# Turning the old state and the prompt keys of an mLSTM head at other places in the stream

## What was changed

The four transposes of the old state leave `scores` and stand between the two output gate projections of the head (groups 8 and 9), and VectorE's copy of the result stands between the two LRU tiles. The keys of the four prompt blocks are turned right behind each block's scores, into NM instead of MS, with a semaphore of their own (`keys_turned`); the keys of the continuing request alone still go through MS. `scores` so waits for NM to be free, which `numerators` did before. A head has 14 uses of MS instead of 16, and all counts follow. One semaphore counts the five final row blocks in place of five.

```diff
-    MS_HEAD, MS_PRE = 16, 14
+    MS_HEAD, MS_PRE = 14, 14
...
                     if c == 0:
                         project(hd, 8)
+                        old_state(hd)
                         project(hd, 9)
...
-            def scores(hd):
+            def old_state(hd):
 
                 pe.wait_ge(c0_in, hd * 32 + 32)
                 b = ms_use(0, hd)
...
                 filled(last)
+
+            def turned_keys(b, j):
+                for ct in range(CT):
+                    last = pe.transpose(b[0:rows_of[j], (j % 2) * HD + ct * P:(j % 2) * HD + (ct + 1) * P], k[:, ct, keys_of(j)], ident)
+                return last
+
+            def scores(hd):
+
                 pe.wait_ge(silu_done, hd * 4 + 6)
+                pe.wait_ge(nm_free, hd + 1)
                 for j in range(J):
                     b = ms_use(1 + j, hd)
...
                     filled(last)
-                for m in range(3):
-                    b = ms_use(6 + m, hd)
-                    for j in range(2 * m, min(2 * m + 2, J)):
-                        for ct in range(CT):
-                            last = pe.transpose(b[0:rows_of[j], (j % 2) * HD + ct * P:(j % 2) * HD + (ct + 1) * P], k[:, ct, keys_of(j)], ident)
-                    filled(last)
+                    if j < JP:
+                        turned_keys(NM[:, j // 2, :], j).then_inc(keys_turned, 1)
+                filled(turned_keys(ms_use(6, hd), JP))
...
             def numerators(hd):
...
                 samples(CT)
-                pe.wait_ge(nm_free, hd + 1)
...
                 lru(hd, 0)
+                emptied(dve.tensor_copy(line(c0t), misc(hd, 0)))
                 lru(hd, 1)
 
             def probabilities(hd):
 
-                emptied(dve.tensor_copy(line(c0t), misc(hd, 0)))
...
                     n = rows_of[j]
-                    b = misc(hd, 6 + j // 2)
+                    if j < JP:
+                        dve.wait_ge(keys_turned, hd * JP + (j + 1))
+                        b = NM[:, j // 2, :]
+                    else:
+                        b = misc(hd, 6)
                     ins = ts(kw[0:n, j, :], b[0:n, (j % 2) * HD:(j % 2) * HD + HD], gcol[0:n, j, ds(hd + H, 1)], None, ALU.mult)
-                    emptied(ins) if j % 2 or j == JP else st.do(ins)
+                    emptied(ins) if j == JP else st.do(ins)
```

More of the change, by code:

```diff
@@ L402, in hawk_mlstm_hmoe_kernel @@
         branch_hi, last_states, rows_copied = sem("branch_hi"), sem("last_states"), sem("rows_copied")
-        bound_kept = sem("bound_kept")
+        bound_kept, keys_turned = sem("bound_kept"), sem("keys_turned")
         kept_full, kept_read = sem("kept_full"), sem("kept_read")
@@ L426, in hawk_mlstm_hmoe_kernel @@
             sem(n) for n in ("sum_ready", "sum_squares", "fin_root", "fin_out"))
-        fin_ready = [sem(f"fin_ready{j}") for j in range(J)]
+        fin_ready = sem("fin_ready")
         rows_of = [P] * JP + [LS]
@@ L433, in hawk_mlstm_hmoe_kernel @@
         HALF = D // 2
-        V_HEAD = 62
+        V_HEAD = 64
         FIN_SETS = (range(0, 3), range(3, J))
@@ L543, in keep_rows, with store_state @@
                 sp.dma_start(kept_dram[ds(hd, 1)].rearrange("a p (w n) -> p (a w) n", w=2), prompt_vk).then_inc(head_out, 16)
-            def store_state(hd, evicted=14):
+            def store_state(hd, evicted=12):
                 await_step(sp, ms_free, hd * MS_HEAD + (MS_PRE + 2 + evicted))
@@ L613, in _ @@
             sp.wait_ge(pj_free, NPJ + 2)
-            sp.wait_ge(ms_free, (H - 1) * MS_HEAD + (MS_PRE + 2 + 9))
+            sp.wait_ge(ms_free, (H - 1) * MS_HEAD + (MS_PRE + 2 + 7))
             sp.wait_ge(head_out, (H - 1) * 64 + 64)
@@ L698, in _ @@
                 j = ORDER[u]
-                sp.wait_ge(fin_ready[j], 1)
+                sp.wait_ge(fin_ready, FIN_ORDER.index(u) + 1)
                 dst = y_prompt[0, P * j:P * (j + 1), :] if j < JP else y_sample[0]
@@ L704, in _ @@
                 cols = slice(half * HALF, half * HALF + HALF)
-                sp.wait_ge(fin_ready[j], half + 1)
+                sp.wait_ge(fin_ready, J + half)
                 sp.dma_start(y_prompt[0, P * j:P * (j + 1), cols], fin[:, j, cols]).then_inc(fin_out, 16)
@@ L973, in squares @@
                 act.wait_ge(nm_full, hd + 1)
-                act.wait_ge(ms_free, hd * MS_HEAD + (MS_PRE + 2 + 11))
+                act.wait_ge(ms_free, hd * MS_HEAD + (MS_PRE + 2 + 9))
                 act.activation(sq[:, :, 0:LP], NM[:, :, 0:LP], ACT.Square)
@@ L1103, in _ @@
             squares(H - 1)
-            head_root(H - 1, 13)
+            head_root(H - 1, 11)
             for m, kts in enumerate(by_head):
@@ L1390, in scores @@
                     filled(last)
-                for m in range(3):
-                    b = ms_use(6 + m, hd)
-                    for j in range(2 * m, min(2 * m + 2, J)):
-                        for ct in range(CT):
-                            last = pe.transpose(b[0:rows_of[j], (j % 2) * HD + ct * P:(j % 2) * HD + (ct + 1) * P], k[:, ct, keys_of(j)], ident)
-                    filled(last)
+                    if j < JP:
+                        turned_keys(NM[:, j // 2, :], j).then_inc(keys_turned, 1)
+                filled(turned_keys(ms_use(6, hd), JP))
             def numerators(hd):
-                b = ms_use(9, hd)
+                b = ms_use(7, hd)
                 pe.wait_ge(dsum_ready, hd + 1)
@@ L1403, in numerators @@
                 filled(pe.matmul(b[:, P:LP], ones, dsum, start=True, stop=True))
-                b = ms_use(10, hd)
+                b = ms_use(8, hd)
                 def samples(c):
@@ L1429, in numerators, with sample_state @@
                     filled(last)
-            def sample_state(hd, u0=11):
+            def sample_state(hd, u0=9):
                 b = ms_use(u0, hd)
@@ L1450, in prompt_state, with head_squares @@
                     last.then_inc(kept_full, 1)
-            def head_squares(hd, u0=14):
+            def head_squares(hd, u0=12):
                 pe.wait_ge(sq_summed, hd + 1)
@@ L1495, in _ @@
             mix(0, 2, [(half, branch_split[0], m + 1) for m, half in enumerate(halves)])
-            head_squares(H - 1, 11)
-            sample_state(H - 1, 13)
+            head_squares(H - 1, 9)
+            sample_state(H - 1, 11)
             pe.wait_ge(mul_done, 1)
@@ L1918, in probabilities @@
                 tt(dsum[:, 2 * P:], dsum[:, 2 * P:], dp[:, 3, 3 * P:LP], ALU.add).then_inc(dsum_ready, 1)
-                dve.wait_ge(ms_free, hd * MS_HEAD + (MS_PRE + 2 + 9))
+                dve.wait_ge(ms_free, hd * MS_HEAD + (MS_PRE + 2 + 7))
                 dve.wait_ge(head_out, hd * 64 + 64)
@@ L1928, in head_results @@
             def head_results(hd, bound=None):
-                den, b = misc(hd, 9), misc(hd, 10)
+                den, b = misc(hd, 7), misc(hd, 8)
                 bound = line(En[:, ds(hd, 1), :]) if bound is None else bound
@@ L1938, in head_results @@
                 emptied(dve.tensor_copy(m_y[:, ds(hd * CT, CT), LP:N], b[:, 0:CT * LS].rearrange("p (c s) -> p c s", c=CT)))
-                dve.wait_ge(ms_free, hd * MS_HEAD + (MS_PRE + 2 + 10))
+                dve.wait_ge(ms_free, hd * MS_HEAD + (MS_PRE + 2 + 8))
                 st.wait()
@@ L1954, in new_norm, with mean_squares @@
                 stt(nout[0:1, 1, :], n0row, decay[0:1], b[0:1, HD:2 * HD], ALU.mult, ALU.add).then_inc(ms_free, 2)
-            def mean_squares(hd, u0=14):
+            def mean_squares(hd, u0=12):
                 st.wait()
@@ L2003, in _ @@
                 squares_sum(hd - 1)
-                new_state(hd - 1, 11)
-                new_norm(hd - 1, 12)
+                new_state(hd - 1, 9)
+                new_norm(hd - 1, 10)
                 conv(hd, 1)
@@ L2036, in _ @@
             gated(0, 0, 3, first_in)
-            mean_squares(H - 1, 11)
+            mean_squares(H - 1, 9)
             inverse_root(H - 1)
@@ L2042, in _ @@
                 if m == 0:
-                    dve.wait_ge(ms_full, (H - 1) * MS_HEAD + (MS_PRE + 16))
+                    dve.wait_ge(ms_full, (H - 1) * MS_HEAD + (MS_PRE + 14))
                     dve.wait_ge(head_out, (H - 1) * 64 + 64 + 16)
                 elif m == 1:
-                    new_state(H - 1, 13)
-                    dve.wait_ge(ms_free, (H - 1) * MS_HEAD + (MS_PRE + 2 + 14))
+                    new_state(H - 1, 11)
+                    dve.wait_ge(ms_free, (H - 1) * MS_HEAD + (MS_PRE + 2 + 12))
                 else:
@@ L2050, in _ @@
                 tt(branch[1][1][:, kts], m_y[:, kts], branch[1][0][:, kts].bitcast(F32), ALU.subtract).then_inc(branch_split[1], 1)
-            new_norm(H - 1, 14)
+            new_norm(H - 1, 12)
             gated(0, 1, 5, first_in)
@@ L2377, in finish @@
                     if u < J - 1:
-                        stt(fin[0:n, j, :], fin[0:n, j, :], rstd[0:n, u:u + 1], gfin[0:n], ALU.mult, ALU.mult).then_inc(fin_ready[j], 1)
```

(3 more changed lines are left out.)

## What the kernel has to compute

```python
s     = einsum('td,sd->ts', qb, kb) * exp(dlog - m_t)        # scores
num   = einsum('ts,sd->td', s, vb) + inter * (C @ qb)         # numerators; C is the old state (256 x 256)
den   = s.sum(-1) + inter * (n @ qb)
h     = num / maximum(abs(den), exp(-m_t))
C_new = decay * C + einsum('tv,tk->vk', vb * wk, kb)          # needs the keys by rows of tokens
...
merged = sigmoid(g_a) * (lru_y @ w_pa) + sigmoid(g_b) * (m_y @ w_pb)
x = x + merged @ w_out
x = x + hmoe(rmsnorm(x))
```

## Baseline

| what | value |
|---|---|
| median of 3 runs | 1013.39 us (1011.29 to 1013.48) |
| the profiled execution | 1010.4 us span |
| TensorE matmul (PE) busy | 964.9 us, 95% |
| VectorE (DVE) busy | 671.7 us, 66% |
| ScalarE (ACT) busy | 550.9 us, 55% |
| GpSimd (POOL) busy | 268.2 us, 27% |
| chain that ended last, by engine | PE 73%, DVE 13%, issue 5%, ACT 3%, DMA 2% |
| TensorE's granted clock, mean | 0.989 |

### Profiler output for the unedited kernel

One profiled execution on the slowest core, in us unless ns is written; L12 is line 12 of the kernel. 1 busy time (PEld: TensorE's weight loads), 2 busy tenths in 40 slices (PEclk: granted clock), 3 DMA queues, 4 the chain that ended last, 5 costly groups with the idle time before them and its releaser, 6 DMA issues.

```text
span 1010.4 us, 16760 instructions
## 1 busy us (share of the span) xinstructions
PE 964.9 (95%) x5977; PEld 849.7 (84%) x5977; DVE 671.7 (66%) x865; ACT 550.9 (55%) x616; POOL 268.2 (27%) x184
## 2 busy tenths in 40 slices
PE   5999899999999999899999999999899999999986
PEld 3999789889978987899999987777788888888874
DVE  5496669759867965711111115389999899898976
ACT  5645534826453482343333224366777787877753
POOL 1014214323422332243443344014201101010162
PEclk9999999999999999899999999999999999999998
DMA  8552131314223222232233268469999999999977
GB/s 285 199 176 64 48 116 53 102 28 143 64 55 116 55 69 71 63 88 83 83 85 97 88 196 302 179 232 342 381 413 414 412 415 413 414 414 414 412 200 194
DMA packets 148840, 201.56 MB, mean 199 GB/s; under 512 B 14664, under 2 KB 91870, under 8 KB 148676
## 3 DMA queue, kind: packets, MB, share of 16 engines
q1 hardware_dynamic: 140586, 173.66, 49.4%
q0 software_dynamic: 4656, 16.21, 5.3%
q10 hardware_dynamic: 3562, 11.23, 2.9%
HBM read 177.11 MB, written 23.97 MB: 199 GB/s over the span
## 4 chain that ended last, share of the span: by engine, by line
PE 73%; DVE 13%; issue 5%; ACT 3%; DMA 2%; POOL 2%; DVEq 1%; POOLq 0%; ACTq 0%; SPq 0%
PE PJ L490 61%; DVE MEM L1864 2%; PE NM L1420 2%; DVE MEM_R L2134 2%; POOL MEM L869 2%; PE PJ L1356 2%; PE MS L1389 1%; DVE MEM L1964 1%; PE MS L1627 1%; DMA MEM<-expert_rows,MEM 1%; PE NM L1562 1%; PE MS L1412 1%; DMA MEM<-in_x_prompt_dram 1%; DVE MEM_R L2050 1%; DVE M_Y L1971 1%
## 5 line engine op out<-in xcount | busy, mean ns | idle before, releaser
L490 PE MATMUL PJ<-MEM_R 128*128 128x272 f32 (+2 forms) x5016 | 802.0, 320 | 11.4 <-DVE MEM_R L2260 2.7
L490 PEld LDWEIGHTS PJ<-MEM_R 128*128 128x128 f32 x5016 | 720.8, 190 | 74.3 <-issue 9.0
L745 POOL TENSOR_TENSOR MEM_R<-RAW,MEM_R 128x1024 fp32r<-128x1024 f32 x72 | 178.5, 2487 | 343.0 <-ACT MEM_R L893 343.0
L2134 DVE TENSOR_TENSOR MEM_R<-CHUNK,MEM_R 128x2048 fp32r<-128x2048 f32 x100 | 225.0, 2289 | 15.8 <-ACT MEM_R L1161 14.5
L1161 ACT CAST MEM_R<-CHUNK 128x2048 fp32r<-128x2048 f32 x100 | 189.4, 1913 | 18.6 <-PE PJ L490 7.1
L893 ACT CAST MEM_R<-RAW 128x1024 fp32r<-128x1024 f32 x81 | 84.2, 1048 | 123.2 <-DMA RAW<-in_w_pb_dram 42.3
L2034 DVE TENSOR_TENSOR MERGED<-PJ,MEM 128x544 f32<-128x544 f32 x14 | 10.1, 725 | 132.4 <-PE PJ L490 132.4
L825 POOL COPY MEM<-MEM 128x1 uint32 (+1 forms) x16 | 20.3, 1270 | 226.6 <-PE MS L1627 226.6
L1864 DVE SCALAR_TENSOR_TENSOR MEM<-MEM 128x548 f32<-128x548 f32 x72 | 58.9, 818 | 8.5 <-DVE MEM L1864 0.9
L955 ACT COPY MEM<-PJ 128x272 f32<-128x272 f32 x24 | 9.1, 377 | 41.3 <-PE PJ L490 41.3
L1179 ACT CAST MEM_R<-MS 128x1024 fp32r<-128x1024 f32 x17 | 17.3, 1016 | 24.4 <-PE MS L1627 24.4
(11 more groups left out here) (341 smaller groups left out, 937.4 us busy)
## 6 DMA issues: line engine op xcount, KB each, us to landing
CHUNK<-in_w_gate_dram SPq DMA_DIRECT2D x34, 1024.0 KB, 8.5
CHUNK<-in_w_up_dram SPq DMA_DIRECT2D x34, 1024.0 KB, 10.0
CHUNK<-in_w_down_dram SPq DMA_DIRECT2D x34, 1024.0 KB, 9.1
RAW<-in_w_in_dram SPq DMA_DIRECT2D x56, 512.0 KB, 3.7
expert_rows<-MEM ACTq DMA_DIRECT2D x15, 512.0 KB, 6.0
expert_rows<-MEM SPq DMA_DIRECT2D x10, 512.0 KB
kept_rows<-MEM SPq DMA_DIRECT2D x4, 1024.0 KB
RAW<-in_w_pa_dram SPq DMA_DIRECT2D x8, 512.0 KB, 3.6
```

Of the source, the lines that this page charges most:

```text
L490: ins = pe.matmul(out, w(a), x(b), start=first and n == 0, stop=last and n == 2)
L745: tt(lo, raw[slot], hi.bitcast(F32), ALU.subtract).then_inc(lo_done, 1)
L2134: tt(moe_hl[c][1], moe_raw[c], moe_hl[c][0].bitcast(F32), ALU.subtract).then_inc(chunk_lo[c], 1)
```

## Timing with the edit

Faster: a run takes 0.78% less time than it did.

| | before | after |
|---|---|---|
| median of 5 runs | 1012.92 us (1011.29 to 1013.48) | 1003.56 us (1000.66 to 1009.15) |
| ratio, 95% interval | | 0.9922 [0.9903, 0.9941] |
| profiled execution's span | 1010.4 us | 999.5 us |
| TensorE matmul busy | 964.9 us | 956.0 us |
| TensorE's granted clock, mean | 0.989 | 0.997 |

The ratio is worth 7.9 us of 1012.92, with 6.0 to 9.8 us in its interval; the two medians lie 9.4 us apart. The forecast was 1005.0 us, a gain of 8.4 us.

A forecast was written before the change was run, and what follows sets the result against it. TensorE was taken to bound the heads, waiting in the scores. Gains of 4 us in the first head, 1.8 in the second, the same in the third and about 0.8 in the last sum to 8.4 us: 1005.0 us, range 1001.5 to 1009.0.

The forecast's parts named there:

- 4 us in the first head: First head's scores: gain of 4 us, with VectorE's other work still holding the third block for about 1 us.
- 1.8 us in each of the middle two: Second head: 8.07 - 5.8 - 0.45 = 1.8 us gained up to the next projection; the same in the third.
- 0.8 us in the last: Last head's scores: about 0.8 us gained, from 6.69 us between the first score matmul and the next projection.
- The wait of about 1 us that was to stay in the first head: First head's third score block: VectorE's other work still holds it for about 1 us after the change.
- the hole behind the first LRU tile: VectorE waits 3.59 us for ScalarE between the LRU tiles; the old state's copy fits there and should cost nothing.
- The rival: Copy between LRU tiles holds the second tile and each head's gates: four times 0.66 us, 1016 us; slower, chance 0.03.
- two banks emptied in turn: Scores: TensorE's time beyond about 6 us of score matmuls and key transposes is waiting for VectorE to empty two banks.
- the second score block's for the copy of the old state: Scores: the copy starts only after the LRU scans and holds up the second block, 2.3 us in the first head.
- key transposes between the score blocks: Scores: they give TensorE work while VectorE empties a bank; the scores should then take some 5.8 us.
- the ring: Scores: the two banks VectorE empties in turn; the change takes the copy of the old state out of them.
- what follows did move forward with TensorE: Behind the scores: numerators, VectorE's chain to the next LRU gates and expert stage should move forward with TensorE's progress.

## Review

### Why the prediction was right, and which step of it failed

**The main cause.** Before, TensorE's score stage (from the first small matmul of a head's scores, with the turn of the old state, to the next projection) hung on two PSUM banks that VectorE had to empty in turn, and it lost time twice: at the second score block, which waited for VectorE's copy of the turned old state, and at the turned keys, which went through the same two banks and waited for VectorE's score and key products. Summed over the four heads, the stage took 34.79 us before and 25.73 us after, with the moved turn of the old state counted: 9.06 us less, for a measured ratio of 0.9922, which is 7.9 us (6.0 to 9.8). Of the 9.06 us, 1.64 are a low clock in the first head of the one profile before, told below. Each part alone gains its share of the stage: with only the old state moved 4.06 us (ratio 0.9979), with only the keys in NM 5.23 us (ratio 0.9958). Their sum, 9.29 us, is nearly the whole, so neither is a detail of the other.

**The sizes.** The forecast put 4 us in the first head, 1.8 us in each of the middle two and 0.8 us in the last, 8.4 us in all. The timelines show 11.53 - 7.03 - 0.36 = 4.14, then 1.92 and 1.91, and 1.09 us. The wait of about 1 us that was to stay in the first head measured 0.97 us. That the first head's 4 us came out is partly luck: the forecast took all of it for waiting, and 1.64 us of it were a low clock, which it did not name.

**The copy costs nothing where it went.** It runs for 0.66 us in the hole behind the first LRU tile, and VectorE still waits 3.48 us for ScalarE after it in the second head, and 3.37 to 3.43 us in the others. The rival, that it would hold up the second tile in each head and cost four times 0.66 us, has no row on its side.

**The step that failed: which waits, and what takes them away.** The prediction put TensorE's lost time down to two banks emptied in turn, which held, but it named one wait there, the second score block's for the copy of the old state. That wait is 2.25 us in the first head, 0.34 us in each of the middle two and none in the last. It named no wait of the turned keys, and there the last bank waited 0.53 to 0.67 us in every head, 2.5 us in all. Of the rows of the kernel before below, the first is from the first head and two are from the second:

```profile
112.99 4.98 PE L1389 MATMUL MS<-MEM 128*128 128x384 f32 x16 [2.25 <-DVE MEM L1904]
...
201.83 3.34 PE L1389 MATMUL MS<-MEM 128*128 128x384 f32 x16 [0.34 <-DVE MEM L1904]
...
207.05 0.39 PE L1395 MATMUL MS<-MEM 128*32 128x128 f32 x2 [0.65 <-DVE MEM L1913]
```

The prediction also said that key transposes between the score blocks gain because they give TensorE work while VectorE empties a bank. With the keys turned into NM behind all the score blocks the stage still gains 7.96 of the 9.06 us (ratio 0.9934). So the place between the scores is worth 1.1 us, 0.60 of it in the first head, once the copy of the old state is out of the way; the keys gain because they no longer need a bank that VectorE has yet to empty. In the kernel that moved only the old state the score matmuls of the second head run without a visible wait, and it is the last key bank that waits, 0.65 us for VectorE's key products. Where the copy stays in the ring, the place does fill a wait: with only the keys in NM the second head's second score block starts 2.21 us after its first, as before (2.23 us), and two key transposes are done in that time.

The Trainium skill, in "PSUM — Partial Sum Buffer", section "PSUM bank collisions raise a hardware error", says that two engines may not be on one bank and quadrant at the same time, at whatever address. By that a key block may not be turned into a bank that VectorE is reading, and banks of their own avoid that; no run here shows a collision, and the numbers above need none.

**What the forecast did not name: the clock.** Part of the first head's 11.53 us was not waiting. Behind its wait of 2.25 us for the copy, the sixteen score matmuls of 384 columns and less took 4.98 us, and 3.34 us in the second head: 1.64 us. Rows of stretches show the granted clock (the numbers behind the stretch: its length, busy us of PE, PEld, DVE, ACT and POOL with their instructions, then clock, DMA share, GB/s). Before:

```profile
108.00:112.00 4.00, 2.74 (x13) 1.43 (x11) 3.81 (x11) 2.40 (x5) 0.26 (x1) 1.00 0.48 130
112.00:116.00 4.00, 3.01 (x7) 1.85 (x8) 2.06 (x5) 3.97 (x9) 1.92 (x6) 0.70 0.01 1
```

After, the same stretch of the first head:

```profile
112.00:116.00 4.00, 3.02 (x23) 2.46 (x23) 2.67 (x8) 3.97 (x10) 1.93 (x6) 1.00 0.00 0
```

With only the keys in NM, where the wait for the copy stays:

```profile
108.00:112.00 4.00, 1.95 (x6) 0.97 (x5) 3.89 (x13) 2.69 (x6) 1.33 (x5) 0.92 0.48 131
112.00:116.00 4.00, 4.00 (x15) 2.69 (x14) 0.78 (x2) 2.88 (x6) 2.50 (x2) 0.66 0.00 0
```

A mean of 0.70 or 0.66 is a stretch that lay partly at 1.2 GHz, the lower of the two levels: in slices of half a microsecond the clock before reads 0.50 from 114.0 to 117.0 us. In the five profiled executions the clock fell in the first head's scores behind the waits of 2.25 and 2.05 us, and not behind those of 1.42, 1.42 and 0.97 us. The Trainium skill's "TensorE: Matmul & The Clock Gate", Part 1, says that the gate follows how busy the array has lately been. The first head's scores agree with that, but the length of a wait alone does not decide: behind the heads TensorE waits 2.34 to 2.36 us for VectorE in all five profiles, and the clock fell there in three of them and not in two.

**Span and median.** The profiled spans differ by 10.9 us, more than the stages explain. By the projection behind the last head's scores the kernel is 381.81 - 373.19 = 8.62 us ahead, so what follows did move forward with TensorE, as the forecast said. By the state vectors' transposes it is 424.90 - 414.34 = 10.56 us ahead. Of these further 1.9 us, 0.4 are a shorter wait for VectorE in front of the continuing request's new state (1.11 us before and with the old state moved alone, 0.71 us in the three kernels with the keys in NM). The other 1.5 are one group of thirty projection matmuls, which starts at 419.51 us before and at 410.47 us after, behind a wait for VectorE. It took 5.55 us before, partly at a low clock, and 4.03 us after. Before, with the stretch's clock of 0.60:

```profile
420.00:424.00 4.00, 4.00 (x23) 4.00 (x22) 0.17 (x1) 0.00 (x0) 1.70 (x1) 0.60 0.20 66
```

After, at 1.00:

```profile
412.00:416.00 4.00, 3.51 (x29) 3.22 (x28) 1.42 (x2) 0.00 (x0) 0.66 (x1) 1.00 0.24 79
```

That part is no work of the change that could be shown: with the keys in NM behind the scores the same group took 5.55 us again, with only the keys in NM 5.29 us, and with only the old state moved 4.03 us. The five runs after the change go from 1000.66 us at a mean clock of 0.997 to 1009.15 us at 0.985, so the median of a few runs moves by more than the parts of the change differ.

**Left open.** The move of the old state alone gains 4.06 us in its stages and 2.1 us (0.5 to 3.7) in its runs. Its profiled execution is 424.90 - 420.22 = 4.7 us ahead at the state vectors' transposes and only 2.3 us at the end. Behind that place, at 653 us, a group of 24 matmuls took 7.11 us at a clock down to 0.50, and 5.43 us before; how much of the lost 2.4 us this is stays open. The 1.64 us of low clock in the first head belong to one profiled execution of the kernel before; whether every run has them was not measured. The ten runs with only the keys in NM lie in two groups: four from 1003.01 to 1004.07 us at mean clocks of 0.992 and 0.993, six from 1006.93 to 1011.70 us at 0.983 to 0.988. So what each part is worth in a whole run is known no closer than its interval. The one semaphore in place of five was not run alone; from the state vectors' transposes to the end, where it stands, the profiles take 585.5 us before and 585.2 us after.

### What to carry to other kernels

When two PSUM banks are used in turn, look at every result that goes through them, and take out what can be computed earlier or has another bank free: here that was worth 9 us of stage time over four heads, with 0.36 us a head for the moved work already taken off, and with 1.6 us of low clock in one profile among them. Look for a hole in the emptying engine to put the eviction in, and for the row that ends the hole, before you fear its cost. A bank of its own counted here for more than the place of the work: with the transposes between the score blocks instead of behind them, 1.1 of 9.06 us were gained.

### What the runs showed of the hardware that was not expected

A wait of TensorE can cost more than its length: behind waits of 2.25 and 2.05 us the clock fell, and the next score matmuls took 4.98 us in place of 3.34, and 2.92 us in place of 1.46. It need not: behind one wait of 2.34 to 2.36 us, which all five profiles have, thirty projection matmuls took 5.55, 5.29 and 5.55 us in three of them and 4.03 us in the other two. The mean granted clock of whole runs scattered from 0.985 to 0.997 over five runs of one and the same kernel, and its time with it by 8.5 us.
